# Stick-breaking attention in a decoder block: one sigmoid for the two heads of a pair, scores in two double buffers

## The diff under test

Two slots, the two heads of a unit, now share one score tile of two PSUM banks, of which there are two, and ScalarE makes each sigmoid for both heads in one instruction. The sigmoid(-z) goes to `left` in SBUF, no longer back to PSUM, and the scan works there in place. A score tile is freed by the second sigmoid and not by the scan. The second sigmoid takes over from the scan the wait for GpSimd to have left the `left` buffer. ScalarE's even turns have the first sigmoid and a copy, its odd turns the second sigmoid and a copy. The constant 1 that the scan reads moves to PSUM.

```diff
@@ -728,7 +728,7 @@
     SLOTS = [(s, a, *u) for s in range(STEPS) for u in UNITS for a in range(2)]
     N = len(SLOTS)
     PER_STEP = N // STEPS
-    ZS, ONS, WS, WTS = 5, 6, 6, 8
+    ZS, ONS, WS, WTS = 2, 3, 6, 8
     LEAD, TURN_LAG, ACT_LAG, DVE_LAG, GATHER_LAG, Y_LAG = 4, 3, 7, 5, 7, 9
     with ExitStack() as ctx:
         def sb(name, shape, dt=F32):
@@ -744,14 +744,14 @@
         ident16 = sb("ident16", [P, P], BF16)
         never16 = sb("never16", [P, P], BF16)
         yt = sb("yt", [P, 4, BANK])
-        on = [sb(f"on{b}", [P, WIDE]) for b in range(ONS)]
-        left = [[sb(f"left{a}{b}", [P, SEQ + 1]) for b in range(2)] for a in range(2)]
+        on = [sb(f"on{b}", [P, 2, WIDE]) for b in range(ONS)]
+        left = [sb(f"left{b}", [P, 2, SEQ + 1]) for b in range(2)]
         w = [sb(f"w{b}", [P, WIDE]) for b in range(WS)]
         wt = [sb(f"wt{b}", [P, WIDE // P, P]) for b in range(WTS)]
-        one = sb("one", [P, 1])
-        z_ps = [ctx.enter_context(nc.psum_tensor(f"a_ps_z{b}", [P, WIDE], F32)) for b in range(ZS)]
+        z_ps = [ctx.enter_context(nc.psum_tensor(f"a_ps_z{b}", [P, 2, WIDE], F32)) for b in range(ZS)]
         wt_ps = [ctx.enter_context(nc.psum_tensor(f"a_ps_wt{b}", [P, BANK], F32)) for b in range(2)]
         y_ps = ctx.enter_context(nc.psum_tensor("a_ps_y", [P, BANK], F32))
+        one = ctx.enter_context(nc.psum_tensor("a_ps_one", [P, BANK], F32))
 
         ahead_loaded = sem("ahead_loaded")
         constants = sem("constants")
@@ -867,24 +867,32 @@
             for m, (s, a, i, k0, k1, first, last) in enumerate(SLOTS):
                 at = SEQ - (i + 1) * P
                 pool.wait_ge(scanned, m + 1)
-                pool.wait_ge(sig_on, m + 1)
+                pool.wait_ge(sig_on, m // 2 + 1)
                 if m >= WS:
                     pool.wait_ge(turned, first_group[m - WS + 1])
-                pool.tensor_tensor(w[m % WS][:, 0:k1 - k0], on[m % ONS][:, 0:k1 - k0],
-                                   left[a][i % 2][:, at + k0 + 1:at + k1 + 1], ALU.mult).then_inc(weighed, 1)
+                pool.tensor_tensor(w[m % WS][:, 0:k1 - k0], on[m // 2 % ONS][:, a, 0:k1 - k0],
+                                   left[i % 2][:, a, at + k0 + 1:at + k1 + 1], ALU.mult).then_inc(weighed, 1)
 
         @block.scalar
         def _(act):
             load_begin(act, 1, slice(0, BANK), begin_loaded[1], begin_loaded[1])
 
-            def sigmoids(m):
-                s, a, i, k0, k1, first, last = SLOTS[m]
-                z = z_ps[m % ZS][:, 0:k1 - k0]
-                act.wait_ge(scored, m + 1)
-                if m >= ONS:
-                    act.wait_ge(weighed, m - ONS + 1)
-                act.activation(on[m % ONS][:, 0:k1 - k0], z, ACT.Sigmoid, scale=SCALE).then_inc(sig_on, 1)
-                act.activation(z, z, ACT.Sigmoid, scale=-SCALE).then_inc(sig_off, 1)
+            def place(pair):
+                s, a, i, k0, k1, first, last = SLOTS[2 * pair]
+                at = SEQ - (i + 1) * P
+                return z_ps[pair % ZS][:, :, 0:k1 - k0], left[i % 2][:, :, at + k0:at + k1], k1 - k0
+
+            def sigmoid_on(pair):
+                z, _, width = place(pair)
+                act.wait_ge(scored, 2 * pair + 2)
+                wait(act, weighed, 2 * (pair - ONS + 1))
+                act.activation(on[pair % ONS][:, :, 0:width], z, ACT.Sigmoid, scale=SCALE).then_inc(sig_on, 1)
+
+            def sigmoid_off(pair):
+                z, off, _ = place(pair)
+                if blocks_of[2 * pair] >= 2:
+                    act.wait_ge(weighed, final_slot[blocks_of[2 * pair] - 2] + 1)
+                act.activation(off, z, ACT.Sigmoid, scale=-SCALE).then_inc(sig_off, 1)
 
             def copies(m):
                 for g in range(first_group[m], first_group[m + 1]):
@@ -897,7 +905,7 @@
 
             for m in range(N + ACT_LAG):
                 if m < N:
-                    sigmoids(m)
+                    (sigmoid_off if m % 2 else sigmoid_on)(m // 2)
                 if m >= ACT_LAG:
                     copies(m - ACT_LAG)
 
@@ -905,22 +913,19 @@
         def _(dve):
             for a in range(2):
                 for b in range(2):
-                    dve.memset(left[a][b][:, SEQ:SEQ + 1], 1.0).then_inc(ones_ready, 1)
-            dve.memset(one[:, :], 1.0).then_inc(ones_ready, 1)
+                    dve.memset(left[b][:, a, SEQ:SEQ + 1], 1.0).then_inc(ones_ready, 1)
+            dve.memset(one[:, 0:1], 1.0).then_inc(ones_ready, 1)
             dve.wait_ge(ones_ready, 5)
 
             def scan(m):
                 s, a, i, k0, k1, first, last = SLOTS[m]
                 at = SEQ - (i + 1) * P
-                dve.wait_ge(sig_off, m + 1)
-                if blocks_of[m] >= 2:
-
-                    dve.wait_ge(weighed, final_slot[blocks_of[m] - 2] + 1)
+                dve.wait_ge(sig_off, m // 2 + 1)
                 if not first:
                     wait(dve, scanned, m - 1)
-                dve.tensor_tensor_scan(left[a][i % 2][:, at + k0:at + k1][:, ::-1], z_ps[m % ZS][:, 0:k1 - k0][:, ::-1],
-                                       one[:, 0:1].to_broadcast([P, k1 - k0]),
-                                       1.0 if first else left[a][i % 2][:, at + k1:at + k1 + 1],
+                part = left[i % 2][:, a, at + k0:at + k1][:, ::-1]
+                dve.tensor_tensor_scan(part, part, one[:, 0:1].to_broadcast([P, k1 - k0]),
+                                       1.0 if first else left[i % 2][:, a, at + k1:at + k1 + 1],
                                        ALU.mult, ALU.bypass).then_inc(scanned, 1)
 
             def copies(m):
@@ -963,20 +968,20 @@
                     half = i // (BLOCKS // 2)
                     pe.wait_ge(q_loaded[half], (s + 1) * 2 * DMA)
                     pe.wait_ge(k_loaded[half], (s + 1) * 8 * DMA)
-                wait(pe, scanned, m - ZS + 1)
+                wait(pe, sig_off, m // 2 - ZS + 1)
                 c0 = k0
                 while c0 < k1:
                     c1 = min(c0 + BANK - (c0 - k0) % BANK, k1, (c0 // HALF + 1) * HALF)
                     r = (2 * s + c0 // HALF) % 3
                     cols = slice(c0 % HALF, c0 % HALF + c1 - c0)
-                    out = z_ps[m % ZS][:, c0 - k0:c1 - k0]
+                    out = z_ps[m // 2 % ZS][:, a, c0 - k0:c1 - k0]
                     diagonal = first and c1 == k1
                     opens = (c0 - k0) % BANK == 0
                     closes = c1 == k1 or (c1 - k0) % BANK == 0
                     pe.matmul(out, q2[a][:, i * P:(i + 1) * P], k2_hi[a][r][:, cols], start=opens, stop=False)
                     mm = pe.matmul(out, q2[a][:, i * P:(i + 1) * P], k2_lo[a][r][:, cols], start=False, stop=closes and not diagonal)
                     if diagonal:
-                        mm = pe.matmul(z_ps[m % ZS][:, k1 - P - k0:k1 - k0], ident16[:, :], never16[:, :],
+                        mm = pe.matmul(z_ps[m // 2 % ZS][:, a, k1 - P - k0:k1 - k0], ident16[:, :], never16[:, :],
                                        start=False, stop=True)
                     c0 = c1
                 mm.then_inc(scored, 1)
```

## What the kernel has to compute

```python
def stick_breaking_attention(q, k, v):
    # q, k, v: 1 x 2048 x 8 x 64, blocks of 128 queries
    def block(args):
        qi, i = args
        logits = einsum('bqhd,bkhd->bhqk', qi, k) * scale
        mask = key_pos[None, :] < q_pos[:, None]
        log_beta = log_sigmoid(logits)
        log_1m_beta = where(mask, log_sigmoid(-logits), 0.0)
        after = cumsum(log_1m_beta, axis=3, reverse=True) - log_1m_beta
        w = where(mask, exp(log_beta + after), 0.0)
        return einsum('bhqk,bkhd->bqhd', w, v)
    out = lax.map(block, (qb, arange(16)))
```

## The kernel as it stood

| what | value |
|---|---|
| time, median of 3 | 2893.5 us (2893.38 to 2896.11) |
| the profiled execution | 2893.11 us, span 2891.3 us |
| first to last scan of the attention stage | 597.9 to 1033.7 us |
| TensorE busy over the span | 2719.9 us, 94% |
| VectorE busy | 1850.8 us, 64% |
| ScalarE busy | 1369.7 us, 47% |
| GpSimd busy | 926.5 us, 32% |
| mean granted TensorE clock | 0.975 of full speed |

### One profiled run, no edit

How to read it: one execution, slowest core, us unless ns; L and a number is a source line. 1 busy time by engine, 2 the same in 40 slices (tenths; PEclk the granted TensorE clock), 3 DMA queues, 4 the chain that set the end, 5 groups by cost and what they waited for, 6 DMA issues and landing times. The chain is left out here.

```text
span 2891.3 us, 43687 instructions
## 1 busy us (share of the span) xinstructions
PE 2719.9 (94%) x14835; PEld 2231.8 (77%) x14835; DVE 1850.8 (64%) x2821; ACT 1369.7 (47%) x2508; POOL 926.5 (32%) x839
## 2 busy tenths in 40 slices
PE   6999978979999989988999899999999999999998
PEld 5888874757777768866888688877888787878787
DVE  6343458958998975546667755565556758484843
ACT  4222225668888864213444555555555424242421
POOL 0010101746766732300000132332333344344442
PEclk9999988989999999998999999999999999999999
DMA  5433345283233133441323243334444465646554
GB/s 175 109 80 94 82 120 92 66 216 79 66 86 84 35 106 102 133 160 48 112 99 115 92 141 128 102 102 162 159 140 142 114 155 121 157 97 170 100 115 85
DMA packets 291144, 328.23 MB, mean 114 GB/s; under 512 B 113816, under 2 KB 220320, under 8 KB 290720
## 3 DMA queue, kind: packets, MB, share of 16 engines
q1 hardware_dynamic: 276704, 291.96, 33.7%
q0 software_dynamic: 13824, 33.56, 7.8%
q10 hardware_dynamic: 464, 0.79, 0.1%
HBM read 206.57 MB, written 126.88 MB: 115 GB/s over the span
## 5 line engine op out<-in xcount | busy, mean ns | idle before, releaser
L3291 PE MATMUL f_ps_bank<-f_big,h_wv 128*128 128x512 f32 x1280 | 503.6, 393 | 26.6 <-DVE f_big L3137 17.2
L3292 PE MATMUL f_ps_bank<-f_big,h_wv 128*128 128x512 f32 x1280 | 501.1, 391 | 0.0
L3293 PE MATMUL f_ps_bank<-f_big,h_wv 128*128 128x512 f32 x1280 | 500.6, 391 | 0.0
L873 POOL TENSOR_TENSOR a_w<-a_on,a_left 128x512 f32<-128x512 f32 (+3 forms) x320 | 304.1, 955 | 142.7 <-DVE a_left L921 130.6
L2977 POOL TENSOR_TENSOR h_w_sum<-h_w_raw 128x512 f32<-128x512 f32 x63 | 91.9, 1459 | 728.5 <-DMA h_w_raw<-in_w_up 453.0
L3034 ACT ACTIVATE h_wv<-h_w_sum 128x512 fp32r<-128x512 f32 x252 | 159.0, 631 | 347.2 <-PE f_ps_bank L3293 332.6
L3291 PEld LDWEIGHTS f_ps_bank<-f_big,h_wv 128*128 128x128 f32 x1280 | 241.8, 189 | 83.7 <-issue 28.6
L3293 PEld LDWEIGHTS f_ps_bank<-f_big,h_wv 128*128 128x128 f32 x1280 | 241.9, 189 | 50.7
L3292 PEld LDWEIGHTS f_ps_bank<-f_big,h_wv 128*128 128x128 f32 x1280 | 241.9, 189 | 49.7
L3133 DVE TENSOR_TENSOR h_wv<-h_w_raw,h_wv 128x512 fp32r<-128x512 f32 x189 | 174.5, 924 | 158.8 <-ACT h_wv L3034 155.1
L3034 ACT ACTIVATE h_wv<-h_w_raw 128x512 fp32r<-128x512 f32 x189 | 118.9, 630 | 197.6 <-PE f_ps_bank L3293 179.8
(11 more groups left out here) (413 smaller groups left out, 6229.7 us busy)
## 6 DMA issues: line engine op xcount, KB each, us to landing
h_w_raw<-in_w_up SPq DMA_DIRECT2D x32, 1024.0 KB, 6.7
a<-h_xr SPq DMA_DIRECT2D x128, 256.0 KB, 3.4
h_w_raw<-a SPq DMA_DIRECT2D x32, 1024.0 KB, 5.1
h_raw<-in_w_down SPq DMA_DIRECT2D x32, 512.0 KB, 6.6
out<-h_xr POOLq DMA_DIRECT2D x64, 256.0 KB, 4.7
out<-h_xr POOLq DMA_DIRECT2D x32, 512.0 KB, 5.6
early<-in_x SPq DMA_DIRECT2D x16, 512.0 KB, 4.5
q<-p_raw SPq DMA_DIRECT2D x64, 128.0 KB, 2.5
```

What stands on the lines that cost most here:

```text
L873: pool.tensor_tensor(w[m % WS][:, 0:k1 - k0], on[m % ONS][:, 0:k1 - k0], left[a][i % 2][:, at + k0 + 1:at + k1 + 1], ALU.mult).then_inc(we ...
L3291: pe.matmul(o, wv(i, 0)[:, k, :], hv(i, 0)[:, k, :], start=(k == 0), stop=False)
L3292: pe.matmul(o, wv(i, 0)[:, k, :], hv(i, 1)[:, k, :], start=False, stop=False)
L3293: mm = pe.matmul(o, wv(i, 1)[:, k, :], hv(i, 0)[:, k, :], start=False, stop=(k == KH - 1))
```

## Measured

Run time went up by 3.0%.

The changed kernel takes 2980.56 us (2979.69 to 2983.07) against 2893.44 us, a ratio of 1.0301 with a 95% interval of 1.0288 to 1.0313: 87.1 us slower. Its profiled span is 2977.9 us, 86.6 us more than before. The scans of the attention stage now begin between 599.2 and 1120.3 us, 521.1 us for 435.8 before, so 85.3 of the 86.6 us lie in this one stage.

The account below looks back on a forecast made before the run. The prediction took VectorE and TensorE, nearly level in the attention stage, to set the pace, not ScalarE. Its added waits summed to 4 to 14 us, 8 us taken, giving 2901 us, range 2879 to 2924.

Parts of the forecast that it names:

- the wait that was priced: Attention stage: scores of pair p wait for the second sigmoid of pair p-2; some 10 us over 160 pairs, less where hidden.
- The second term: Start of each head pair: second sigmoid waits for GpSimd to leave the running-product buffer; 8 us at most, half likely.
- nearly level: Attention stage: VectorE and TensorE run almost equally full, VectorE idle 12.5 us ahead of wide copies, waiting for transposes.
- The prediction's way to a faster kernel: Attention: scores free of scans, ScalarE gains 55 us, VectorE's 12.5 us idleness and as much of copies go; 2874 us; faster 0.28.
- The scan kept its length: VectorE's attention scan: same length and one operand in PSUM, so the same 1.2 to 1.27 us expected.
- 1036 estimated: ScalarE in attention: a 1024-element sigmoid estimated as 604 + 4 x 108 = 1036 ns.
- The 320 starts saved on ScalarE: Attention sigmoids: half of 640 removed, about 172 ns a start, freeing about 55 us of ScalarE; none counted as time gained.

## Looking back

### Why the prediction was wrong

It forecast 2901 us (2879 to 2924), some 8 us slower; the change made the kernel 87 us slower, 2980.6 us. Slower had the largest chance, 0.52, so the direction was met; the mechanism and the size missed.

**The main cause.** ScalarE's first sigmoid now waits for the scores of both heads. TensorE makes the second head's scores one turn before it transposes the odd slot's weights, and those transposes need a PSUM buffer that ScalarE empties only behind that sigmoid. So the copy, which belongs to scores of long ago, waits for new scores, and TensorE, which makes the new scores, waits for the copy. One such loop of score, sigmoid, copy, transposes, value products and next score, read from the timeline, took 3.53 us. Over the stage a pair of slots took 3.24 us on average for 2.71 us before, and 160 times the difference is 85 us. In the 200 us from 700 to 900, TensorE had been busy 200.00 us and was busy 173.31. Two runs show it from both sides: the changed kernel with ScalarE's copies one turn earlier took 2893.1 us, so that the whole loss was gone; and the old kernel with nothing but the sigmoids' wait moved to both heads' scores took 2988.8 us. That last kernel with the copies one turn earlier took 2894.7 us. Neither the wait nor the lag of seven costs anything alone; together they cost 97 us.

**The step that failed: the wait that was priced.** The prediction looked for trouble in the score tiles: scores of a pair wait for the second sigmoid of the pair two before, with 0.40 us left for three hand-overs, some 10 us lost. In the changed kernel the tile had been free for 1.44 us (median, and never less than 0.40 us) before the even slot's scores began. With the copies earlier the tile had been free for 0.80 us (median); that kernel keeps this wait and took 2893.1 us. The term was worth nothing that could be measured. Its working put the cost too high in two places. It added up whole lengths, 2.68 us, where neighbouring instructions of ScalarE overlap: at one pair a first sigmoid of 1.02 us, a copy of 0.48 and a second sigmoid of 1.03 ran within 2.32 us. And it took 0.2 us for a hand-over, where a first sigmoid for which ScalarE stood idle began 0.04 us (median) after the scores ended. Nor does its sum follow from its parts: 0.1 us a pair would be 16 us and not some 10, and three hand-overs of 0.2 us against 0.40 us would be short by 0.2 us a pair, 32 us.

What stood in its place was the transposes' wait. It stands in no edited line: the transposes wait for one of their two PSUM buffers. The changed order of ScalarE's queue moved their copies behind a later score, and the prediction followed only the sigmoids through that queue, not the copies between them.

**The second term: the buffers of the running product.** It was priced at 4 of at most 8 us, for the second sigmoid's wait for GpSimd at the start of each head pair. It was too large. ScalarE never stood idle ahead of a second sigmoid in the changed kernel (0.0 us), and 1.0 us in all in the one with the copies earlier, which still has this wait and is at 1.0001 of the old one (0.9991 to 1.001, so within about 3 us).

**Who sets the pace.** VectorE and TensorE were called nearly level. By the windows TensorE alone was full before, 200.00 us against 180.38 of VectorE. From that row every new wait of TensorE would have had to be listed, with what its releaser stands behind. The kernel has no slack there: 65.6 of the 85 us in the stage are idle matmul time ahead of the transposes. Most of the rest shows as busy time of TensorE, 451.65 us over the stage for 431.41 before, for the same matmuls; why it is longer stays open. The prediction's way to a faster kernel, 2874 us, counted on VectorE no longer waiting for transposes. (Its own terms, 12.5 us and as much again, would give 2868.5.) With the stall removed VectorE did wait less for them, 10.0 us where it had waited 30.7, but 36.7 us for sigmoids where it had waited 10.8, and the kernel was no faster than the old one.

**What was right.** The scan kept its length (1237 ns for 512 elements; 1206 and 1266 ns before, without and with a carried start). The prediction gave as the reason that one operand stays in PSUM; with both in SBUF the scan took 1723 ns. The double-width sigmoid took 1030 ns for 1036 estimated. The 320 starts saved on ScalarE bought no time: with the stall removed, ScalarE's busy time in 200 us fell from 176.77 to 164.77 us, and the kernel took the same time as before. Nor were 55 us freed: ScalarE's busy time over the whole kernel fell from 1369.7 to 1345.1 us, by 25 us, since two sigmoids of 512 elements that followed each other started 0.48 us apart (median) though each lasts 0.60 us. The Trainium skill, "ScalarE: Activation LUTs", in "Rules for kernel authors", budgets about 0.83 ns an element and about 0.3 us for an ACTIVATE whose bias comes by pointer. These sigmoids are given no bias; the trace agrees on the slope, (1030 - 817) / 256 = 0.83 ns, and has less for the rest, 1030 - 1024 x 0.83 = 180 ns.

**How the profile misled.** It put the largest share of the transposes' wait down to GpSimd's products, 89.6 us over matmuls and weight loads, and hardly any to the copy, 0.3 us. Counted slot by slot, the products had been done 5.1 us before the transposes (median of odd slots) and the copy 0.10 us before. At one such wait GpSimd had ended a later slot's product 0.2 us before, and the one waited for 5.55 us before.

**What stays open.** A third buffer for the transposes was tried only together with the constant 1 in SBUF: 2999.6 us, with the transposes waiting for the slowed products and no longer for the copy. What it is worth with the constant in PSUM was not tried, nor was the old kernel with its copies one turn earlier and nothing else.

### What to carry to other kernels

When an instruction on an in-order engine is given a later release, go through everything that stands behind it in that queue, and ask which engine waits for each of these and whether that engine also makes the release: a copy behind a sigmoid closed a loop here that cost 3%. The lag of such a copy is one number, and moving it by one turn gave back the whole 87 us here: try it before judging the fusion. Where an instruction waits for several semaphores, count the records through the program's order before you believe the name of the releaser.

### What the runs showed of the hardware

A scan on VectorE with both operands in SBUF slows down along with GpSimd's products from SBUF. With the constant 1 of the scan, one value a partition, in PSUM the scan of 512 elements took 1237 ns and the product 1092 ns; with it in SBUF they took 1723 and 1901 ns, and the kernel 3001.7 us for 2893.1 us. The Trainium skill, "SBUF — State Buffer", "Who interferes with whom", says that a VectorE instruction with two SBUF inputs contends with a GpSimd instruction that reads SBUF, and one with at most one SBUF input doesn't, outside the modes that use both ports. The runs agree, and they show that a broadcast of a single element counts as such an input: the old kernel had this element in SBUF and its other operand in PSUM, the changed one the reverse, and both had products of 1091 ns. So the move of the constant into a PSUM bank of its own, an inconspicuous line of the diff, mattered: with the copies one turn earlier the kernel is 108 us slower without it. In the changed kernel as it stands, with the late copies, the move alone was not undone.
